# Sample index scores interleaved with the prompt's, and a different order of the threshold searches, in a one-core decoder layer

## The chip, the core and the metric

The kernel runs on one core of one Trainium2 chip, in fp32. The metric is the device time of one execution in microseconds (us), as the median of several runs. Five engines run side by side, each through its own list of instructions in order: TensorE (PE, with its weight loads listed as PEld), VectorE (DVE), ScalarE (ACT), GpSimd (POOL), and SyncE (SP), which only issues transfers. They meet at semaphores: an engine that waits holds everything queued behind the waiting instruction.

## The reference, cut to what matters

One decoder layer for two groups of requests: a prompt of 1024 tokens and 8 sample tokens with a cache of 2048 tokens each. Of attention, this matters here:

```python
def indexer_select(qi, wi, ki, q_pos, k_pos, n_top):
    s = jnp.einsum('bqhd,bld->bqhl', qi, ki) * IDX_DIM ** -0.5
    w = wi * IDX_HEADS ** -0.5
    score = jnp.einsum('bqh,bqhl->bql', w, jax.nn.relu(s))
    score = jnp.where((k_pos[None, :] <= q_pos[:, None])[None], score, -jnp.inf)
    return lax.top_k(score, n_top)[1]
# prompt: k, v of the selected keys, softmax with a position bias
# sample: the same over ki_past = cache_idx_k[page_table] and one new key
# h = x + merge(pool branch, attention, sigmoid gates) @ w_out, then RMSNorm and SwiGLU FFN
```

There are 4 index heads (`IH`) of 64 elements (`HD`), `n_top` is 256 in both groups, and the prompt's queries come in 8 blocks of 128.

## The kernel before

All code is written out engine by engine; the order on each engine is the order of the program text, and no scheduler moves anything. The part before the feed-forward network goes through these stages, by the name of the TensorE line that does each:

- **Natural projections** (L464, L468) with their transposes (L477): k, v, index queries and index keys of all 9 token tiles. ScalarE copies results out and sends them to memory (`natural_out`).
- **Prompt index scores** (L500). Blocks 0 and 1 of 128 queries need no selection, so blocks 2 to 7 are scored, each with 4 heads: 24 units n of 1 or 2 matmuls of up to 512 columns, in PSUM banks 4 to 7. ScalarE applies the relu (L1023) into one of two buffers `rl`, and VectorE weights and sums (L1293, L1296) into `SC`. A unit n waits for the relu of n-2.
- **Sample index scores.** The 8 sample queries are spread into `ZI` (L508, L511, L1028 to L1037). Then, for each sample b, GpSimd gathers the cached index keys (L832, ring `kid` of two, in the same storage as `rl`), TensorE transposes them (L519), ScalarE copies them to `kidT` (L1045), and TensorE multiplies (L523, and L525 for the new key), accumulating in banks 2 and 3. After all 8: the heads are joined (L531, L533), the result transposed (L535) and copied to `SS` (L1058), which raises `ss_ready`.
- **u and q projections** (L540): 8 slabs of three chunks (c = 0, 1, 2) of 344 tokens, 24 chunks, written as two hardware loops. GpSimd computes the windowed sums of the pooling branch after the first 12 chunks (L872 to L895, "the mixer").
- **Sample key logits** (L594, L581), with the sample's tie sums (L567, L568) at step `TIES_AT` = 9 of 16; then the sample mask is added (L606 to L611) and `S_ready` raised; then the pooling matmuls (L624).
- **Projection of the pooling branch** (L687, 24 chunks `x`), with pieces of the sample's softmax and values between chunks. `transpose_max` (L631) stands ahead of chunk 0 and waits for the row maximum that VectorE writes into `smx` (L1420). ScalarE's `high_slab(1)` (L1125) at chunk 21 waits for `mask_ready` = `NSEL` = 6, that is for all six selection masks.
- **Gates** (L714), **prompt attention** (L730 to L765), then output projection and feed-forward (L1673, L108, ...), with their own helper.

VectorE meanwhile finds for each row the value of its 256th largest score by bisection on the bits, 32 rounds per search: `count` (L1343) counts the scores at or above the threshold, `update` (L1311, L1314) sets the next bit. Before, it does: blocks 2 and 3 together; then the sample with blocks 4 and 5 (slice `FIRST`, each round with a fold over lanes, L1372 to L1384); the masks of blocks 2 to 5 (`to_mask`, L1331 to L1340); the sample's ties (L1395 to L1409); then blocks 6 and 7, and inside that search, after round `SAMPLE_AT` = 8, the sample's maximum and weights (L1415 to L1437); last the masks of blocks 6 and 7.

Of the kernel before, what the change touches and what calls it, by code (L numbers as in the profile page):

```python
# [16 lines left out]
P = 128  # L17
# [62 lines left out]
def decoder_layer(nc, x_prompt, x_sample, cache_k, cache_v, cache_idx_k, state_pool, page_table, ln1, w_in,  # L80
# [30 lines left out]
    with ExitStack() as outer:  # L111
# [49 lines left out]
        with ExitStack() as ctx:  # L161
# [3 lines left out]
            def sem(name):  # L165
                return sem_in(ctx, name)
# [131 lines left out]
            consts_made = sem("consts_made"); poolw_in = sem("poolw_in"); upto_made = sem("upto_made")  # L298
# [8 lines left out]
            kid_in = [sem(f"kid_in{b}") for b in range(2)]  # L307
# [7 lines left out]
            KT_ready = sem("KT_ready"); KT_evac = sem("KT_evac"); KT_used = sem("KT_used"); S_ready = sem("S_ready"); S_evac = sem("S_evac"); S_filled = sem("S_filled")  # L315
# [15 lines left out]
            U_ITEMS, Q_ITEMS = 4, 4  # L331
            N_CONST_DMA = 2 + 1 + NB
# [108 lines left out]
            def _(pe):  # L441
# [50 lines left out]
                n = 0  # L492
                for i in range(FIRST_TOPK, NBLK):
                    for h in range(IH):
                        half = slice(h % 2 * HD, h % 2 * HD + HD)
                        if n >= 2:
                            pe.wait_ge(relu_done, n - 1)
                        for c0 in range(0, lens[i], 512):
                            w = min(512, lens[i] - c0)
                            last = mm(ps[:, 4 + 2 * (n % 2) + c0 // 512, 0:w], qiT[half, h // 2, tile_cols(i)],  # L500
                                      kiT[half, c0:c0 + w], start=True, stop=True)
                        last.then_inc(idx_ready, 1)
                        n += 1


                pe.wait_ge(qid_ready, 1)
                for h in range(IH):
                    last = tr(ps[:, 0, h * NB:(h + 1) * NB], qid[:, h, :, :].rearrange("p f d -> p (f d)"), ident[0:NB, 0:NB])  # L508
                last.then_inc(zi_ready, 1)
                pe.wait_ge(zw_made, 2)  # L510
                mm(ps[0:64, 1, 0:NB], zw[:, :], ident[0:NB, 0:NB], start=True, stop=True).then_inc(zi_ready, 1)  # L511
                pe.wait_ge(zi_copied, 1)
                pe.wait_ge(relu_done, n)
                for b in range(NB):
                    pe.wait_ge(kid_in[b % 2], 16 * (b // 2 + 1))
                    if b:
                        pe.wait_ge(kidT_evac, b)
# [1518 lines left out]
```

## Time and profile before

| | us |
|---|---|
| median of three runs | 1769.74 (1765.91 to 1772.0) |
| span of the profiled execution | 1768.4 |
| TensorE busy in it | 1669.3 |
| VectorE busy in it | 777.9 |
| ScalarE busy in it | 478.8 |
| GpSimd busy in it | 444.5 |

The profiled execution shows one run in detail. Busy times are sums over all stages, while each stage has its own limit, so the stage from 130 to 510 us, which the change touches, has to be read by itself: which engine waits, for what, and what that holds up.

### The profile page before, as it was taken

Reading aid. Unit: us, or ns where it says so; the run is one execution under the profiler, and the core shown is the slowest. Engines: PE = TensorE matmul, PEld = TensorE weight load, DVE = VectorE, ACT = ScalarE, POOL = GpSimd, SP = SyncE. Lnnn points to the kernel's source line nnn. Section 1 sums busy time; section 2 is a strip of 40 time slices with the busy share of each in tenths; the row PEclk is TensorE's granted clock in tenths of the full one; section 3 lists DMA queues with packets and bytes.
Section 4 is the critical chain, followed back from the end, with each engine's and each line's share of the span. In section 5 each row is a group of like instructions: output and inputs, shape, how many; then the busy total and the mean of one; then the engine's idle time right before and its main releaser. Section 6 shows DMA issues by size and latency. Waiting matters only on the chain.

```text
span 1768.4 us, 25675 instructions
## 1 busy us (share of the span) xinstructions
PE 1669.3 (94%) x10060; PEld 1423.2 (80%) x10060; DVE 777.9 (44%) x1927; ACT 478.8 (27%) x923; POOL 444.5 (25%) x379
## 2 busy tenths in 40 slices
PE   7997799889979998899999999999999999999997
PEld 4544366556569766688899899999999999999996
DVE  2215999976940176412154442332322323323315
ACT  2114201354342365421143412112112121121113
POOL 3000106322324432111111332232232232222220
PEclk9996899999989899999999999999999999999999
DMA  5500511254821000222301321111111111111002
GB/s 175 107 21 15 182 36 38 94 204 135 265 77 48 13 2 21 67 58 60 96 24 37 91 76 49 48 47 47 47 46 39 35 49 44 47 47 47 0 1 108
DMA packets 115843, 116.95 MB, mean 66 GB/s; under 512 B 17439, under 2 KB 104111, under 8 KB 112686
## 3 DMA queue, kind: packets, MB, share of 16 engines
q1 hardware_dynamic: 102471, 73.74, 14.0%
q0 software_dynamic: 5312, 39.33, 7.0%
q10 hardware_dynamic: 7982, 2.83, 0.6%
q8 instruction: 51, 0.84, 0.2%
q14 instruction: 27, 0.21, 0.0%
HBM read 107.66 MB, written 8.45 MB: 66 GB/s over the span
## 4 chain that ended last, share of the span: by engine, by line
PE 56%; DVE 1%; ACT 1%; DMA 0%; issue 0%; DVEq 0%; ACTq 0%
PE banks L108 52%; PE banks L1673 3%; DMA out_dram<-yo 0%; DVE yo L1997 0%; PE banks L1662 0%; ACT XH L1830 0%; DVE rinv L1962 0%; ACT junk L1904 0%; ACT sH L1823 0%; ACT resid L1827 0%; PE banks L1765 0%; PE banks L1711 0%; DVE gated L1917 0%; ACT fst L1906 0%; ACT rinv L1874 0%
## 5 line engine op out<-in xcount | busy, mean ns | idle before, releaser
L108 PE MATMUL banks<-hnH,wH 128*128 128x344 f32 x1056 | 338.7, 321 | 3.8 <-DVE sg L1971 3.8
L108 PE MATMUL banks<-hnH,wL 128*128 128x344 f32 x1056 | 337.4, 320 | 0.0
L1795 POOL TENSOR_TENSOR wL<-w_raw,wH 128x1024 fp32r<-128x1024 f32 (+1 forms) x55 | 155.8, 2851 | 204.2 <-ACT wH L1854 203.8
L108 PEld LDWEIGHTS banks<-hnH,wH 128*128 128x128 f32 x1056 | 198.9, 188 | 4.4 <-issue 4.3
L108 PEld LDWEIGHTS banks<-hnH,wL 128*128 128x128 f32 x1056 | 198.8, 188 | 0.0
L1985 DVE TENSOR_TENSOR resid<-resid,banks 128x344 f32<-128x344 f32 x264 | 135.1, 513 | 107.2 <-PE banks L108 107.2
L1343 DVE TENSOR_SCALAR_CACHE_REDUCE pta<-SC,thr 128x384 uint8<-128x384 f32 (+2 forms) x192 | 176.1, 942 | 4.6 <-POOL SC L839 2.5
L108 PE MATMUL banks<-aH,wH 128*128 128x344 f32 x528 | 169.3, 321 | 1.6 <-DVE resid L1985 1.6
L108 PE MATMUL banks<-aH,wL 128*128 128x344 f32 x528 | 169.7, 321 | 0.0
L108 PE MATMUL banks<-hnL_lo,wH 128*128 128x344 f32 x528 | 169.0, 320 | 0.0
L108 PE MATMUL banks<-aL,wH 128*128 128x344 f32 x528 | 168.5, 319 | 0.0
L108 PE MATMUL banks<-hnL_hi,wH 128*128 128x344 f32 x528 | 168.4, 319 | 0.0
L1801 POOL TENSOR_TENSOR aL<-ha,aH 128x344 fp32r<-128x344 f32 x66 | 61.4, 932 | 331.3 <-ACT aH L1882 331.3
L108 PE MATMUL banks<-XH,sH 128*128 128x344 f32 x384 | 123.8, 322 | 1.5 <-DVE gated L1917 1.5
L1975 DVE TENSOR_TENSOR ha<-banks,rinv 128x344 f32<-128x344 f32 x66 | 34.1, 517 | 206.1 <-PE banks L108 206.1
L108 PE MATMUL banks<-XH,sL 128*128 128x344 f32 x384 | 122.6, 319 | 0.0
L108 PE MATMUL banks<-XL,sH 128*128 128x344 f32 x384 | 122.5, 319 | 0.0
L1854 ACT ACTIVATE wH<-w_raw 128x1024 fp32r<-128x1024 f32 (+1 forms) x55 | 64.8, 1218 | 192.3 <-PE banks L108 192.3
L540 PE MATMUL banks<-hT,big 128*128 128x344 f32 x384 | 114.3, 461 | 0.7 <-ACT I L1058 0.7
L1971 DVE TENSOR_TENSOR sg<-banks,rinv 128x344 f32<-128x344 f32 x66 | 34.1, 517 | 172.4 <-PE banks L108 172.1
L540 PEld LDWEIGHTS banks<-hT,big 128*128 128x128 f32 x384 | 74.3, 194 | 39.9 <-issue 2.1
L1882 ACT ACTIVATE aH<-ha 128x344 fp32r<-128x344 f32 x66 | 32.5, 492 | 252.0 <-DVE ha L1978 252.0
(295 smaller groups left out, 2987.1 us busy)
## 6 DMA issues: line engine op xcount, KB each, us to landing
w_raw<-in_w_gate_up_dram SPq DMA_DIRECT2D x44, 512.0 KB, 4.1
w_raw<-in_w_down_dram SPq DMA_DIRECT2D x11, 1024.0 KB, 4.9
big<-in_w_in_dram SPq DMA_DIRECT2D x12, 512.0 KB, 3.9
W<-in_x_prompt_dram SPq DMA_DIRECT2D x8, 512.0 KB, 6.8
slab_raw<-in_w_in_dram SPq DMA_DIRECT2D x8, 512.0 KB, 4.4
x_nat<-in_x_prompt_dram SPq DMA_DIRECT2D x8, 512.0 KB, 4.2
slab_raw<-in_w_out_dram SPq DMA_DIRECT2D x8, 512.0 KB, 3.9
out_dram<-yo SPq DMA_DIRECT2D x8, 512.0 KB, 2.6
```

Source lines behind the costliest of these rows:

```text
L108: last = nc.tensor.matmul(out, w_cols(w, k), x_cols(x, k), start=(k == 0 and j == 0), stop=(k == nk - 1 and j == 2))
L540: last = mm(ps[:, bank, 0:CH], big[:, s, k, :], hT[:, k, c * CH:(c + 1) * CH], start=k == 0, stop=k == KD - 1)
L1343: V.tensor_scalar(at_least[:, c, 0:lens[i]], scs[i], thrF[:, col_of[i]:col_of[i] + 1], None, ALU.is_ge, ALU.add, accum_out=into).then_inc( ...
L1673: last = mm(ps[:, 3 + c, 0:CH], ap_w[:, s, k, :], qT[:, k, chunk(c)], start=k == 0, stop=k == 3)
L1795: gp.tensor_tensor(wL[p], w_raw[p], f32(wH[p]), ALU.subtract).then_inc(w_lo, 1)
L1801: gp.tensor_tensor(aL[:, f, chunk(c)], ha[:, n % 2, :], f32(aH[:, f, chunk(c)]), ALU.subtract).then_inc(act_lo, 1)
L1854: A(wH[PARTS[a]], w_raw[PARTS[a]], ACT.Copy).then_inc(w_hi, 1)
L1882: A(aH[:, f, chunk(c)], ha[:, n % 2, :], ACT.Copy).then_inc(act_hi, 1)
L1971: V.tensor_tensor(sg[:, n % 2, :], ps[:, 2 * (n % 2), 0:CH], rinv[c], ALU.mult).then_inc(g_scaled, 1)
L1975: V.tensor_tensor(ha[:, n % 2, :], ps[:, 2 * (n % 2) + 1, 0:CH], rinv[c], ALU.mult).then_inc(u_scaled, 1)
L1985: V.tensor_tensor(resid[:, m, chunk(c)], resid[:, m, chunk(c)], ps[:, 4 + n % 4, 0:CH], ALU.add).then_inc(y_done, 1)
```

## The change

TensorE: the sample's index-score steps move between the prompt's 24 units. After unit 1 the sample queries are spread; after every third unit come the scores of the previous sample and the transposes of the next. The new-key matmuls all come at the end. The two hardware loops of the projections are written out; the head join goes behind chunk 1, the transpose behind chunk 2, and chunk 4 is preceded by the wait for `ss_ready`. `TIES_AT` goes from 9 to 1.

GpSimd: the gathers of `kid` go to a ring of four in the storage of `qT`, which is free at that time; four start during the natural projections, the others one by one beside the causal fills of the prompt scores. ScalarE follows TensorE's order.

VectorE: the search of the sample with blocks 4 and 5 now comes first, then blocks 2 and 3 with the sample's ties settled inside it after round `TIES_IN` = 11, then the four masks, then blocks 6 and 7 as before.

```diff
-            kid = W[:, 0:2048].rearrange("p (b n) -> p b n", b=2)
+            kid = qT[:, :, :].rearrange("p a n -> p (a n)")[:, 0:4 * 1024].rearrange("p (b n) -> p b n", b=4)
-            TIES_AT, SAMPLE_AT = 9, 8
+            TIES_AT, TIES_IN, SAMPLE_AT = 1, 11, 8
 # tensor
-                pe.wait_ge(relu_done, n)
-                for b in range(NB):
-                    pe.wait_ge(kid_in[b % 2], 16 * (b // 2 + 1))
...
+                for n in range(PROMPT_UNITS):
+                    prompt_scores(n)
+                    if n == 1:
+                        spread_sample_queries()
+                    b, r = divmod(n, 3)
+                    if r == 2:
+                        if b:
+                            sample_scores(b - 1)
+                        transpose_sample_keys(b)
+                sample_scores(NB - 1)
+                pe.wait_ge(relu_done, PROMPT_UNITS)
...
-                pe.wait_ge(ss_ready, 1)
-                for first, per, at in ((0, 16, 0), (U_ITEMS, 32, 32)):
-                    with pe.Fori(0, 2) as it:
...
+                for x in range(3 * (U_ITEMS + Q_ITEMS)):
+                    if x == 4:
+                        pe.wait_ge(ss_ready, 1)
+                    slab_chunk(x)
+                    if x == 1:
+                        join_sample_heads()
+                    if x == 2:
+                        transpose_sample_scores()
+                    if x == 3 * U_ITEMS:
+                        transpose_state()
+                        transpose_last_u()
 # gpsimd
-                            pool.wait_ge(relu_done, IH * (NBLK - FIRST_TOPK))
-                            pool.wait_ge(score_step, IH * (NBLK - FIRST_TOPK))
...
+                pool.wait_ge(nat_ready, NT - 2)
+                for b in range(4):
+                    load_kid(b)
...
+                for i in range(FIRST_TOPK, NBLK):
+                    if i - FIRST_TOPK + 4 < NB:
+                        load_kid(i - FIRST_TOPK + 4)
+                    hide_later_keys(i)
 # scalar
+                copy_sample_queries()
+                for n in range(PROMPT_UNITS):
+                    relu_scores(n)
+                    if n == 1:
+                        copy_spread_queries()
+                    if n and n % 3 == 0:
+                        copy_sample_keys(n // 3 - 1)
+                copy_sample_keys(NB - 1)
 # vector
-                dve.wait_ge(causal_done, 2)
-                bisect_pair(slice(3, 5), (2, 3), 0, 0)
                 dve.wait_ge(causal_done, NSEL)
                 dve.wait_ge(ss_ready, 1)
                 FIRST = slice(SAMPLE, 3)
...
+                bisect_pair(slice(3, 5), (2, 3), 3 * BITS, 2 * BITS + 1)
                 for k, i in enumerate((2, 3, 4, 5)):
                     to_mask(k, i)
...
+                dve.wait_ge(mask_ready, 4)
                 bisect_pair(slice(5, 7), (6, 7), 5 * BITS, 4 * BITS + 2)
```

On TensorE, where the prompt scores of block 2 begin, before (`I` holds index queries and keys; the sample's steps come only 24 units later, as the second piece shows):

```order
L500 MATMUL banks<-I 128x384 x4
L500 MATMUL banks<-I 128x512 x5
L500 MATMUL banks<-I 128x128
...
L500 MATMUL banks<-I 128x512 x8
L508 MATMUL banks<-ident,small 128x8 x4
L511 MATMUL banks<-ident,zw 64x8
L519 MATMUL banks<-ident,W 128x128 x8
L523 MATMUL banks<-W,ZI 64x512 x2
L525 MATMUL banks<-I,ZI 32x1
```

The same place in the changed kernel (`ident,qT` are the transposes of a sample's cached keys, `W,ZI` its scores):

```order
L502 MATMUL banks<-I 128x384 x2
L509 MATMUL banks<-ident,small 128x8 x4
L512 MATMUL banks<-ident,zw 64x8
L502 MATMUL banks<-I 128x384
L521 MATMUL banks<-ident,qT 128x128 x8
L502 MATMUL banks<-I 128x384
L502 MATMUL banks<-I 128x512 x2
L527 MATMUL banks<-W,ZI 64x512 x2
L521 MATMUL banks<-ident,qT 128x128 x8
L502 MATMUL banks<-I 128x512 x3
```

Each sample's 8 transposes and 2 score matmuls now stand between units of the prompt.

On TensorE, at the end of the sample's scores and the start of the projections, before:

```order
L525 MATMUL banks<-I,ZI 32x1
L531 MATMUL banks<-wsel,W 128x8 x16
L533 MATMUL banks<-rsn,wselx 128x1
L535 MATMUL banks<-ident,I 128x128
L546 UNCONDITIONAL_BRANCH
L546 ISA
L551 ISA
L540 MATMUL banks<-hT,big 128x344 x8
```

and in the changed kernel:

```order
L543 MATMUL banks<-I,ZI 32x1 x8
L555 MATMUL banks<-hT,big 128x344 x16
L562 MATMUL banks<-wsel,qT 128x8 x16
L564 MATMUL banks<-rsn,wselx 128x1
L555 MATMUL banks<-hT,big 128x344 x8
L568 MATMUL banks<-ident,I 128x128
L555 MATMUL banks<-hT,big 128x344 x80
```

The join and the transpose, on which `SS` depends, moved behind two and three chunks of the projection.

On VectorE, what follows the prompt's scores, before (`cntA` belongs to the search of blocks 2 and 3, `lane_cnt` to the sample's):

```order
L1349 TENSOR_SCALAR W<-rowid 128x8 x2
L1343 TENSOR_SCALAR pta,cntA<-SC,thr 128x384
L1343 TENSOR_SCALAR pta,cntA<-SC,thr 128x512
L1311 TENSOR_SCALAR rej<-cntA 128x2
L1314 SCALAR_TENSOR_TENSOR thr<-rej,thr 128x2
```

and in the changed kernel:

```order
L1392 TENSOR_SCALAR W<-rowid 128x8 x2
L1413 TENSOR_SCALAR I,lane_cnt<-I,thr 128x129
L1386 TENSOR_SCALAR pta,I<-SC,thr 128x640
L1417 STREAM_TRANSPOSE I<-lane_cnt 128x32
L1419 TENSOR_REDUCE lane_tot<-I 128x2
L1386 TENSOR_SCALAR pta,I<-SC,thr 128x768
```

The first search is now the one that reads `SS`; the number of rounds, masks and other VectorE instructions is unchanged.

## Rows read from the trace of the kernel before

**Rows 1.** The page: each engine's busy us, share of the span, instructions.

```profile
span 1768.4 us, 25675 instructions
PE 1669.3 (94%) x10060; PEld 1423.2 (80%) x10060; DVE 777.9 (44%) x1927; ACT 478.8 (27%) x923; POOL 444.5 (25%) x379
```

**Rows 2.** Waits, 150 to 700 us: who waited for whom: us in total, times, longest.

```profile
ACT gH L1125 <- DVE SC L1340: 14.9, 1, 14.9
...
PE banks L675 <- ACT ZI L1135: 10.4, 1, 10.4
...
DVE I L1395 <- PE banks L568: 8.0, 1, 8.0
```

**Rows 3.** Timeline, where the masks end: start us, busy us, operation, [idle before].

```profile
494.37 0.61 PE L667 MATMUL banks<-vN,ZI 8*32 8x256 f32 x2
...
501.40 1.23 DVE L1340 SCALAR_TENSOR_TENSOR SC<-pta 128x1024 f32<-128x1024 uint8 x1
502.72 1.06 ACT L1125 ACTIVATE gH<-big 128x1024 fp32r<-128x1024 f32 x1 [14.87 <-DVE SC L1340]
```

**Rows 4.** Timeline, DVE and PE around the sample's maximum.

```profile
402.61 1.22 DVE L1420 TENSOR_REDUCE smx<-I 128x2 f32<-128x1026 f32 x1
...
409.06 0.27 PE L631 MATMUL banks<-ident,smx 128*2 128x128 f32 x1 [0.64 <-ACT UD L1106]
...
409.37 0.28 DVE L1424 TENSOR_REDUCE ZI<-banks 2x32 f32<-2x128 f32 x1 [5.55 <-PE banks L631]
```

**Rows 5.** Timeline of DVE, rounds of the first two searches (one L1311 each).

```profile
172.85 0.61 DVE L1343 TENSOR_SCALAR_CACHE_REDUCE pta<-SC,thr 128x384 uint8<-128x384 f32 x1 [2.48 <-POOL SC L839]
...
231.08 0.17 DVE L1311 TENSOR_SCALAR rej<-I 128x3 int32<-128x3 f32 x1
...
269.56 0.17 DVE L1311 TENSOR_SCALAR rej<-I 128x3 int32<-128x3 f32 x1
...
272.77 0.17 DVE L1311 TENSOR_SCALAR rej<-I 128x3 int32<-128x3 f32 x1
...
282.81 2.31 DVE L1381 COPY I<-lane_tot 128x32 f32<-128x32 f32 x1
...
347.46 0.17 DVE L1311 TENSOR_SCALAR rej<-I 128x3 int32<-128x3 f32 x1
```

**Rows 6.** Timeline of PE: prompt scores, sample scores, join, projections.

```profile
131.51 0.92 PE L500 MATMUL banks<-I 64*128 64x384 f32 x4 [0.42 <-DVE I L1242]
...
150.41 3.63 PE L500 MATMUL banks<-I 64*128 64x512 f32 x8 [0.31 <-ACT W L1023]
154.24 3.99 PE L500 MATMUL banks<-I 64*128 64x512 f32 x8 [0.20 <-ACT W L1023]
...
161.37 2.79 PE L500 MATMUL banks<-I 64*128 64x512 f32 x8 [0.20 <-ACT W L1023]
164.47 2.90 PE L500 MATMUL banks<-I 64*128 64x512 f32 x8 [0.30 <-ACT W L1023]
...
182.28 1.10 PE L519 MATMUL banks<-ident,W 128*128 128x128 f32 x8
184.49 1.93 PE L523 MATMUL banks<-W,ZI 128*64 128x512 f32 x4 [1.11 <-ACT W L1045]
...
213.48 1.95 PE L531 MATMUL banks<-wsel,W 32*128 32x8 f32 x32 [1.61 <-ACT rsn L1049]
...
217.25 58.56 PE L540 MATMUL banks<-hT,big 128*128 128x344 f32 x192 [0.66 <-ACT I L1058]
```

**Rows 7.** Busy us by engine in stretches of 3 us, then PEclk, DMA.

```profile
132.00:135.00 3.00, 2.23 (x10) 1.10 (x7) 1.57 (x3) 1.75 (x4) 0.00 (x0) 0.86 0.00 0
...
156.00:159.00 3.00, 2.64 (x8) 1.07 (x5) 0.79 (x2) 1.37 (x2) 0.00 (x0) 0.66 0.00 0
...
219.00:222.00 3.00, 3.00 (x7) 1.69 (x6) 2.79 (x13) 0.00 (x0) 0.00 (x0) 0.50 0.00 0
222.00:225.00 3.00, 3.00 (x10) 2.00 (x9) 2.79 (x11) 0.00 (x0) 0.00 (x0) 0.85 0.01 3
```

More of the change, by code:

```diff
@@ L491, in _ @@
                 pe.wait_ge(natT_evac, NT)
-                n = 0
-                for i in range(FIRST_TOPK, NBLK):
-                    for h in range(IH):
[L495 to L503, printed above, removed]
@@ L506, in _, with prompt_scores @@
[L506 to L512, printed above, removed]
-                pe.wait_ge(relu_done, n)
-                for b in range(NB):
-                    pe.wait_ge(kid_in[b % 2], 16 * (b // 2 + 1))
-                    if b:
+                def prompt_scores(n):
+                    i, h = divmod(n, IH)
+                    i += FIRST_TOPK
+                    half = slice(h % 2 * HD, h % 2 * HD + HD)
+                    if n >= 2:
+                        pe.wait_ge(relu_done, n - 1)
+                    for c0 in range(0, lens[i], 512):
+                        w = min(512, lens[i] - c0)
+                        last = mm(ps[:, 4 + 2 * (n % 2) + c0 // 512, 0:w], qiT[half, h // 2, tile_cols(i)],
+                                  kiT[half, c0:c0 + w], start=True, stop=True)
+                    last.then_inc(idx_ready, 1)
@@ new lines, in _, with slab_chunk @@
+                last.then_inc(sidx_used, 1)
+                def slab_chunk(x):
+                    n, c = divmod(x, NCH)
+                    if c == 0:
+                        pe.wait_ge(big_in[n % 2], 16 * (n // 2 + 1) if n < U_ITEMS else 32 + 32 * ((n - U_ITEMS) // 2 + 1))
+                    if x >= 6:
+                        pe.wait_ge(uq_evac, x - 5)
+                    for k in range(KD):
+                        last = mm(ps[:, x % 6, 0:CH], big[:, n % 2, k, :], hT[:, k, chunk(c)], start=k == 0, stop=k == KD - 1)
+                    last.then_inc(uq_ready, 1)
@@ new lines, in transpose_state, with transpose_last_u @@
+                def transpose_state():
+                    pe.wait_ge(st_in, 16)
+                    for g in range(NG):
+                        last = tr(ps[:, 6, g * 120:(g + 1) * 120], st_nat[:, g * P:(g + 1) * P], ident[0:120, 0:120])
+                    last.then_inc(stT_ready, 1)
+                def transpose_last_u():
+                    pe.wait_ge(uq_evac, 3 * U_ITEMS)
+                    for g in range(NG):
+                        last = tr(ps[0:POOLBUF + NB, 7, g * P:(g + 1) * P], U[:, g, 16 + SEQ - POOLBUF:16 + TOK], ident[:, :])
+                    last.then_inc(uT_ready, 1)
@@ L1042, in _, with copy_sample_keys @@
+                def copy_sample_keys(b):
                     act.wait_ge(kid_used, b + 1)
+                    if b == 0:
+                        act.wait_ge(natT_ready, NT)
+                        for w in range(2):
+                            act.wait_ge(nat_out[w], 48 * len(range(w, NT, 2)))
                     if b >= 2:
```

226 lines of the change are left out of this document (110 added, 116 removed).

## The prediction

> **What bounds the kernel now.** The page says TensorE: 1669.3 of 1768.4 us [rows 1]. That is a mean over stages, and the change touches only 130 to 510 us, so I read that stretch for waits that reach TensorE. The list of waits has one: 10.4 us before L675, released by ScalarE, which had itself waited 14.9 us for VectorE's last mask [rows 2]. The timeline shows the same: TensorE is done with L667 at 494.37 + 0.61, the last mask ends at 501.40 + 1.23 = 502.6, and only then does `high_slab(1)` run on ScalarE, with the value copies that TensorE needs queued behind it [rows 3]. So at 502 us the bound is not TensorE but VectorE's chain of searches and masks. Follow that chain backwards. It has another meeting with TensorE at the sample's maximum: VectorE writes `smx` from 402.61 to 403.8, TensorE reaches `transpose_max` (L631) only at 409.06, and VectorE waited 5.5 us for that [rows 4]. Before that it waited 8.0 us for the tie sums [rows 2], and it started its first round at 172.85 [rows 5]. Hence two chains, nearly equal in length: TensorE's is late at 409 by 5.3 us, VectorE's is late at 502 by 7.6 us. Whatever is taken from TensorE ahead of 409 pays only if VectorE's chain gets shorter too, and what decides that is when VectorE can start and what it waits for.
>
> **TensorE's front part, which gets shorter.** Before, scores of the prompt start at 131.51 and the projections at 217.25 [rows 6], 85.7 us. In the changed kernel the same matmuls run with the waits filled. At the full clock the last pairs of 1024-column units are 164.47 - 161.37 = 3.10 us apart, 1.51 ns a column; the 24 units have 4 x (384 + 512 + 640 + 768 + 896 + 1024) = 16896 columns, so 25.6 us. A sample costs 1.10 for its transposes and 1.87 or so for its scores [rows 6], 8 x 2.9 = 23.2 us. Spreading the queries, the last copy of `kidT`, which nothing covers, and the eight new-key matmuls add some 3 us. Together 52 us, at the earliest 131.5 + 52 = 183.5, a little less where waits of the prompt's units are now filled: 182. But the clock was not full there. It is 0.86 in 132 to 135 on its way to 0.50, the lower level of 1.2 GHz, and 0.66 in 156 to 159 on its way back to 1.00 (2.4 GHz) [rows 7]; a pair of 1536 columns took 154.24 - 150.41 = 3.83 us then, 2.5 ns a column [rows 6]. Nearly 25 us went at that level. When the projections started at 217.25 with TensorE never idle, it was 0.50 in 219 to 222 and already 0.85 in 222 to 225, so some 6 us [rows 7]. With the sample's steps between the units the stretch is denser than before and looser than the projections, so I take a low stretch of 10 to 15 us, between the two, nearer the dense one. Each low microsecond does about half the work, so it adds 5 to 7 us: the projections start at T = 189. Bounds: 182 with no low stretch, 199 with one that lasts until 170. TensorE's gain here is 217 - 189 = 28 us.
>
> The gathers cost TensorE nothing: four are issued during the natural projections, and each later slot is refilled at least six units ahead of its use. On GpSimd they stand ahead of the causal fills, which nobody needs before all scores are done. `qT` is written only from chunk 12 of the projections on, long after its last use as ring. The removed hardware loops had no visible gap: 192 rows in 58.56 us, 4.88 a chunk [rows 6].
>
> In the changed order GpSimd's gathers and fills fall beside VectorE's two-input score sums. By the Trainium skill, "SBUF — State Buffer", section "SBUF: two separate sides", VectorE and GpSimd have one port pair in common, held for a whole instruction, and an operation with two SBUF inputs can be shut out by a GpSimd one. By that rule four gathers of the length of one each 1 us and six fills could put, as an estimate, about 5 us into the score loop, and the forecast below would be 1798; I keep my value, since VectorE is busy for only 1.57 and 0.79 of 3 us there [rows 7].
>
> **VectorE's chain, which gets later.** This is the term that decides. The search that now comes first needs `SS`. Its join stands behind chunk 1, its transpose behind chunk 2: two chunks 9.8, join 1.95 and its copy and the wait 0.3, chunk 2 4.9, transpose and copy 0.8 (the chunk and the join by [rows 6], the copies estimated), so `ss_ready` comes at T + 17.8 = S, about 207. VectorE is done with the scores when TensorE is, and then has nothing to do for some 20 us. Before, it started at 172.85 [rows 5]. So it starts 34 us late.
>
> What it gets back: the 8.0 us wait for the ties goes away [rows 2], because the tie sums are made at the start of the key logits and used inside the second search. From the first round to the end of `smx` it was 403.8 - 172.85 = 231.0, less 8.0 is 223.0 us of work [rows 4, 5]. The rounds are the same and only change places; 32 rounds of each search, none removed. The part of it that depends on its neighbours is GpSimd's mixer: a round of the sample's search takes 272.77 - 269.56 = 3.21 us, 31 of them would be 99.5, but 347.46 - 231.08 = 116.4 passed, 16.9 more, because small operations stretch beside the mixer, such as a lane copy of 32 elements that took 2.31 us [rows 5]. The mixer comes after chunk 11, about T + 61 to T + 108, and the sample's search runs from T + 18 to T + 138, so it again lies wholly beside it, and I keep the 16.9. Whether it collides a little more or less: +-5 us for the range.
>
> So `smx` is ready at S + 223.0 = 430, and TensorE's `transpose_max` starts then instead of at 409.06. TensorE itself is there much earlier, even with a wait of some 10 us for the first search at the tie sums (it reaches them near 318, the search ends near S + 120 = 327), by about 390 to 395. It now waits some 35 us in front of L631. This wait is new, and behind it stand all 24 chunks of L687, the sample's softmax and its values.
>
> From L631 to the last mask it was 502.6 - 409.06 = 93.6 us [rows 3, 4], and nothing in it changes, but for the clock: after its long wait TensorE restarts at the lower level. The two chunks that VectorE's next steps wait for take 4.8 us at the full clock; a low stretch of 4 to 6 us adds 2 to 3, I take 2.5. The last mask ends at S + 223.1 + 93.6 + 2.5 = S + 319.2, so 526 instead of 502.6: the shift is S - 183.4 = 23.6 us. TensorE, at chunk 23, still arrives before that (7.6 us of slack less the low stretch), so its own lost time there costs nothing more. Behind this point both kernels do the same work in the same order, so the shift is the end's. The sum against the profiled execution: 1768.4 + 23.6 = 1792.0; the median stands 1.3 above that span, so **1793 us**.
>
> **The rivals.** (a) *The clock returns at once and the mixer disturbs less.* T = 182, S = 200, shift 16; with 2.5 less for the restart and 5 less of contention about 9 us: 1779. This is the lower end of my range and the same mechanism. (b) *The clock stays low through the whole stage*, as it did for nearly 25 us before. Everything at 2.5 ns a column, and a sample at twice 2.9 us, gives 42 + 46 + 6 = 94 us, T about 225, S about 243 to 247, shift 60: 1830. Against it: even before, with gaps of 0.2 to 0.3 us at each pair, it came back within 156 to 159 [rows 6, 7]. (c) *Faster: VectorE's chain is shorter than I count, and TensorE's gain passes through.* The point is S = 183.4: only if `ss_ready` comes before that does the end move forward, or if as much goes out of VectorE's 223 us. The one thing there that could go is the mixer's 16.9 us; without it, with T = 182 and no restart cost, the shift is 16.6 - 16.9 - 2.5 = -3 us: 1767; and if VectorE had to wait for nothing at either meeting, TensorE's 28 us and the 10.4 of L675 would both be gained: 1731. Against it: the same two engines do the same operations beside each other, and S below 183.4 would want the front part done in 34 us where its bare work is 52. (d) *The change does not fill the gaps*: the units wait for relus and copies of each other (ScalarE gets eight more copies in the loop), T is 205, shift 40: 1809. ScalarE was busy for 1.75 and 1.37 of 3 us there [rows 7], so this would be a matter of latencies, not of load.
>
> **How the numbers follow.** The chain as summed, with its bounds for the low stretch and the contention: 0.80, 1779 to 1808. Rival (b) and the worse half of (d): 0.07. Rival (c), TensorE's gain passing in part or whole: 0.08. Something that cancels to nothing: 0.05. The range is 1779 to 1808: S from 200 to 218 and +-5 for the contention, and some 2 in 10 outside. A measurement of this kernel can tell some 0.3% (5.3 us) from no change. So slower 0.87, same 0.05, faster 0.08.
>
> **What would show it.** In the profile of the changed kernel: the projections' first chunk starts at 189 (182 to 199), with the clock back at 1.00 by 150; VectorE idle from about 190 to 207, released by ScalarE's copy into `SS`; no wait of VectorE for the tie sums; a wait of TensorE of 5 to 20 us at the tie sums and of 30 to 40 us before the transpose of `smx`, released by VectorE's maximum; the last mask at 526 with TensorE again waiting a few us for ScalarE behind it; everything behind it the same but later by 24. The prediction is wrong if VectorE's first round starts before 190, if its work up to `smx` is far from 223 us, or if TensorE does not wait at the maximum.

## The result and the profile after

The changed kernel takes **1794.01 us** (median of 4 runs, 1792.62 to 1795.21); the kernel before, timed beside it, 1770.87 us (median of 4). The ratio is estimated at 1.0145, 95% interval 1.0112 to 1.0178 (the quotient of the two medians, 1.0131, lies inside it): slower by 1.3 to 1.5%. 1793 was forecast, with a range of 1779 to 1808. Every ratio below is such an estimate against the kernel before, timed beside the kernel in question. Over all these comparisons single executions of the kernel before took 1760.2 to 1778.7 us, with a mean granted clock of 0.985 in the shortest and 0.972 in the longest, so a difference of a few us between two profiles can be the clock's alone.

The page of the kernel after, its span and the engines' busy time, as [rows 1]:

```profile
span 1790.9 us, 25584 instructions
PE 1659.0 (93%) x10060; PEld 1416.3 (79%) x10060; DVE 776.7 (43%) x1927; ACT 477.8 (27%) x923; POOL 443.1 (25%) x379
```

TensorE is busy for 10 us less than before and the span is 22.5 us longer: what was saved came back as waiting, and more than that. The lines have moved: the projections are L555 (before L540), the tie sums L598 (L567), `transpose_max` L662 (L631), the new-probability matmuls L673, the first matmul that needs the last mask's release L706 (L675), VectorE's masks L1383 (L1340), `high_slab(1)` L1168 (L1125).

The list of waits of the kernel after, 120 to 620 us, as [rows 2] (who waited for whom: us in total, times, longest):

```profile
PE banks L662 <- DVE smx L1464: 37.1, 1, 37.1
...
DVE I L1413 <- ACT I L1111: 22.5, 1, 22.5
...
PE banks L598 <- DVE I L1432: 16.3, 1, 16.3
...
ACT gH L1168 <- DVE SC L1383: 13.4, 1, 13.4
...
DVE e8p L1475 <- ACT I L1194: 9.5, 1, 9.5
...
PE banks L706 <- ACT ZI L1178: 8.7, 1, 8.7
```

Before, TensorE had one wait of this size in the stretch, 10.4 us. Now it has 37.1, 16.3 and 8.7. VectorE's 22.5 us are the wait for `SS`. The timeline of TensorE and VectorE puts the places (start us, busy us, operation, [idle before]); this answers [rows 3 to 6]:

```profile
178.75 1.55 PE L502 MATMUL banks<-I 64*128 64x512 f32 x3 [1.10 <-ACT W L1056]
...
187.18 9.52 PE L555 MATMUL banks<-hT,big 128*128 128x344 f32 x32
...
205.89 0.35 DVE L1413 TENSOR_SCALAR_CACHE_REDUCE I<-I,thr 128x129 f32<-128x129 f32 x1 [22.50 <-ACT I L1111]
...
429.07 1.22 DVE L1464 TENSOR_REDUCE smx<-I 128x2 f32<-128x1026 f32 x1
430.44 0.37 PE L662 MATMUL banks<-ident,smx 128*2 128x128 f32 x1 [37.13 <-DVE smx L1464]
...
522.75 1.22 DVE L1383 SCALAR_TENSOR_TENSOR SC<-pta 128x1024 f32<-128x1024 uint8 x1
526.75 1.01 PE L706 MATMUL banks<-odd_head,ZI 128*128 128x2 f32 x4 [8.74 <-ACT ZI L1178]
```

The projections start 30 us earlier than before (187.18 against 217.25), yet VectorE starts 33.0 us later (205.89 against 172.85), the maximum comes 26.5 us later, and the last mask 21.3 us later (523.97 against 502.63). L706 is 21.35 us later than its equal was (505.40), and that is the end's shift but for 1.1 us.

Busy us by engine in short stretches of the kernel after, then the granted clock (PEclk), DMA share, GB/s, as [rows 7]:

```profile
132.00:135.00 3.00, 2.90 (x17) 1.74 (x14) 1.46 (x3) 1.85 (x7) 0.00 (x0) 0.88 0.00 0
135.00:138.00 3.00, 2.85 (x9) 0.98 (x7) 0.20 (x1) 0.52 (x2) 0.96 (x1) 0.55 0.14 18
138.00:141.00 3.00, 2.98 (x7) 0.82 (x8) 1.85 (x3) 1.87 (x3) 0.29 (x1) 1.00 0.46 157
...
430.00:434.00 4.00, 3.56 (x7) 2.22 (x8) 0.79 (x3) 0.00 (x0) 0.00 (x0) 0.50 0.00 0
434.00:438.00 4.00, 4.00 (x14) 2.43 (x13) 0.00 (x0) 0.99 (x4) 0.00 (x0) 0.92 0.00 0
...
530.00:533.00 3.00, 3.00 (x12) 3.00 (x12) 1.79 (x4) 2.90 (x8) 0.00 (x0) 0.50 0.23 69
```

The clock was low (0.55) for one of these stretches at the start, and again after the wait of 37.1 us, until about 434. The last 1.1 us of the 22.5 lie here too: at 530 to 533, 3.3 to 6.3 us behind the start of L706, it is still at 0.50. In the kernel before it was 0.90 in 509 to 512, 3.6 to 6.6 us behind the start of L675:

```profile
509.00:512.00 3.00, 3.00 (x19) 3.00 (x19) 1.78 (x4) 2.87 (x8) 0.00 (x0) 0.90 0.14 40
```

### The profile page after: what moved, and what is told of

Read it like the earlier page. It is cut to its first block, busy times and chain, and to the rows that moved or that the text cites. A ratio compares the mean times of both kernels' runs of the same rounds, so it can differ in the third digit from the quotient of the medians.

```text
span 1790.9 us, 25584 instructions
## 1 busy us (share of the span) xinstructions
PE 1659.0 (93%) x10060; PEld 1416.3 (79%) x10060; DVE 776.7 (43%) x1927; ACT 477.8 (27%) x923; POOL 443.1 (25%) x379
## 4 chain that ended last, share of the span: by engine, by line
PE 55%; DVE 1%; ACT 1%; DMA 0%; issue 0%; DVEq 0%; ACTq 0%
PE banks L108 52%; PE banks L1718 3%; DMA out_dram<-yo 0%; DVE yo L2042 0%; PE banks L1707 0%; ACT XH L1875 0%; DVE rinv L2007 0%; ACT junk L1949 0%; ACT sH L1868 0%; ACT resid L1872 0%; PE banks L1810 0%; PE banks L1756 0%; DVE gated L1962 0%; ACT fst L1951 0%; ACT rinv L1919 0%
## 5 line engine op out<-in xcount | busy, mean ns | idle before, releaser
L1386 DVE TENSOR_SCALAR_CACHE_REDUCE pta<-SC,thr 128x640 uint8<-128x640 f32 (+2 forms) x192 | 176.1, 942 | 2.2
L555 PE MATMUL banks<-hT,big 128*128 128x344 f32 x384 | 113.5, 458 | 0.0
L555 PEld LDWEIGHTS banks<-hT,big 128*128 128x128 f32 x384 | 73.5, 192 | 38.3 <-issue 1.4
L108 PEld LDWEIGHTS banks<-aH,wH 128*128 128x128 f32 x528 | 99.1, 188 | 1.8 <-DVE resid L2030 1.8
```

The source lines that it names most:

```text
L108: last = nc.tensor.matmul(out, w_cols(w, k), x_cols(x, k), start=(k == 0 and j == 0), stop=(k == nk - 1 and j == 2))
L555: last = mm(ps[:, x % 6, 0:CH], big[:, n % 2, k, :], hT[:, k, chunk(c)], start=k == 0, stop=k == KD - 1)
L1386: V.tensor_scalar(at_least[:, c, 0:lens[i]], scs[i], thrF[:, col_of[i]:col_of[i] + 1], None, ALU.is_ge, ALU.add, accum_out=into).then_inc( ...
```

## The experiments

**Theory A** is the prediction's: the time follows from VectorE's chain (first round, work, waits up to the last mask), and the new waits of TensorE are its symptoms. **Theory B**: TensorE's own waits cost the time, since behind them it is short of work or clock. **Theory C**, where a text names it, is the special rival of that run.

### Only VectorE's order put back

The changed TensorE order is kept; blocks 2 and 3 are searched first again, the ties settled behind the four masks, the tie sums at step 9.

```diff
-            TIES_AT, TIES_IN, SAMPLE_AT = 1, 11, 8
+            TIES_AT, TIES_IN, SAMPLE_AT = 9, 99, 8
...
+                dve.wait_ge(causal_done, 2)
+                bisect_pair(slice(3, 5), (2, 3), 0, 0)
                 dve.wait_ge(causal_done, NSEL)
...
-                bisect_pair(slice(3, 5), (2, 3), 3 * BITS, 2 * BITS + 1)
                 for k, i in enumerate((2, 3, 4, 5)):
                     to_mask(k, i)
+                settle_sample_ties()
```

> The changed kernel with VectorE's old order (blocks 2 and 3 searched first, ties settled behind the four masks, TIES_AT 9); the interleaved scores stay. Theory A (VectorE's chain sets the end, and it starts when its first search may start): it starts at about 184.5 instead of 205.9, its work to the sample's maximum is 223 to 224.5 us, so the maximum is ready at about 408, TensorE waits some 20 us for it, and the last mask ends at about 501 to 502, where before it was 502.6. Time 1768 to 1773, the kernel before within 0.3%. Theory B (the interleaving itself costs time, by its gathers, copies and clock, and the order of the searches is secondary): still 1785 or more.

Measured: 1769.26 us, ratio 1.0005 (0.9981 to 1.0028). The timeline of this kernel:

```profile
406.37 1.22 DVE L1467 TENSOR_REDUCE smx<-I 128x2 f32<-128x1026 f32 x1
407.74 0.37 PE L662 MATMUL banks<-ident,smx 128*2 128x128 f32 x1 [10.51 <-DVE smx L1467]
...
502.15 1.22 DVE L1383 SCALAR_TENSOR_TENSOR SC<-pta 128x1024 f32<-128x1024 uint8 x1
506.15 1.01 PE L706 MATMUL banks<-odd_head,ZI 128*128 128x2 f32 x4 [9.43 <-ACT ZI L1178]
```

The whole loss is gone, and nothing is gained: TensorE has its projections 28 us earlier (189.39) and stands 17.75 us at the tie sums and 10.5 at the maximum. The last mask ends at 503.37, against 502.63 before. VectorE's chain, not TensorE's, holds the end. Why this chain gains nothing either, though it no longer waits 8.0 us for the tie sums and 5.5 at the maximum, its first round tells:

```profile
185.51 0.61 DVE L1386 TENSOR_SCALAR_CACHE_REDUCE pta<-SC,thr 128x384 uint8<-128x384 f32 x1
```

Before, it started at 172.85. With the sample's steps between the prompt's units, the prompt's last scores come later, and VectorE starts 12.7 us later; its wait at `e8p` is 9.7 us instead of 7.5 besides.

### Only VectorE's order in the kernel before

```diff
-            TIES_AT, SAMPLE_AT = 9, 8
+            TIES_AT, TIES_IN, SAMPLE_AT = 1, 11, 8
...
-                dve.wait_ge(causal_done, 2)
-                bisect_pair(slice(3, 5), (2, 3), 0, 0)
...
+                bisect_pair(slice(3, 5), (2, 3), 3 * BITS, 2 * BITS + 1)
                 for k, i in enumerate((2, 3, 4, 5)):
                     to_mask(k, i)
```

> The kernel before with only VectorE's new order (sample with blocks 4 and 5 first, TIES_AT 1, ties settled inside the search of blocks 2 and 3). Theory A: the first round waits for ss_ready, which comes at 217 there, 11 us later than the 205.9 of the changed kernel, so the end is 11 us later than the changed kernel's: 1805, 35 us above the kernel before. Theory B (the order of the searches is secondary): within 10 us of the kernel before, 1780 at most.

Measured: 1808.1 us, ratio 1.0236 (1.0188 to 1.0283). VectorE's first round:

```profile
217.04 0.35 DVE L1372 TENSOR_SCALAR_CACHE_REDUCE I<-I,thr 128x129 f32<-128x129 f32 x1 [46.71 <-ACT I L1058]
```

The new order alone costs 34 us of span (1802.4 against 1768.4; the profiled execution is the shortest of its four, and by the medians it is 38 to 42 us, more than the 35 that I expected). The new TensorE order alone costs nothing; together it is 22.5, because the latter brings `SS` 11 us earlier. VectorE starts 44.2 us later here (217.04 against 172.85), and the end moves by less, since its waits for TensorE at the tie sums and the maximum go.

### The head join ahead of the projections

```diff
+                join_sample_heads()
+                transpose_sample_scores()
                 for x in range(3 * (U_ITEMS + Q_ITEMS)):
...
-                    if x == 1:
-                        join_sample_heads()
-                    if x == 2:
-                        transpose_sample_scores()
```

On ScalarE, the copies of chunks 0 and 1 move behind the copy into `SS`.

> The changed kernel with the join of the sample's heads and its transpose ahead of chunk 0 of the projections instead of behind chunks 1 and 2. TensorE then idles some 3 us there, uncovered. Theory A: ss_ready comes 5 us after the last sample score, near 192.5 instead of 205.9; the maximum and the last mask come 13 us earlier: 1781. Theory B (TensorE's own work sets the end): 1797, 3 us more.

Measured: 1779.81 us, ratio 1.0064 (1.0041 to 1.0087). VectorE's first round starts at 193.22, 12.7 us earlier than in the kernel after; the last mask ends 10.9 us earlier (513.10); the span is 12.3 us shorter. Each microsecond of `ss_ready` was worth about one at the end. TensorE's wait at the maximum grew meanwhile, from 37.1 to 39.0 us, without harm.

### More work for TensorE ahead of the maximum

If TensorE's waits cost nothing, some 28 us of idle multiplications ahead of `transpose_max` should leave the kernel after alone, and should lengthen the kernel before, whose slack there is small.

```diff
+                for z in range(48):
+                    mm(ps[:, 3, 0:CH], ident[:, :], aP[:, 0, 0:CH], start=True, stop=True)
                 transpose_max()
```

> The changed kernel with 48 more matmuls of 344 columns (about 29 us of TensorE) into an unused bank, right ahead of the transpose of the sample's maximum. Theory A: TensorE waits 37 us there for VectorE, so the added work fits into the wait: 1794, or 1792 because TensorE's clock is then not low when it goes on. Theory B (TensorE's own work sets the end): 1823.

> The same 48 matmuls at the same place in the kernel before. Theory A: TensorE was the late one there (VectorE waited 5.5 us for it), so all of the 29 us reach the end: 1799, between 1796 and 1801. Theory B (TensorE has slack there in this kernel as well): 1770 to 1780.

Measured: 1795.32 us in the kernel after (ratio 1.0159, 1.0113 to 1.0204), and 1793.97 us in the kernel before (1.0152, 1.0096 to 1.0209). TensorE at the maximum of the first, and VectorE's wait for the same transpose in the second (list of waits):

```profile
431.24 0.37 PE L662 MATMUL banks<-ident,smx 128*2 128x128 f32 x1 [5.43 <-DVE smx L1466]
```

```profile
DVE ZI L1426 <- PE banks L631: 32.9, 1, 32.9
```

The same work (28.0 us in both profiles) costs at most 2.5 us of span in one kernel (1793.4 against 1790.9; the medians differ by 1.3) and 25.8 us in the other. Theory A stands, though the kernel before came out 5 us under the 1799 that I expected: L631 moved by 25.7 us (409.06 to 434.75), not by 29. One more thing is in these two, the restart. Busy us and granted clock behind the maximum, in the first and in the second:

```profile
431.00:435.00 4.00, 3.76 (x8) 2.32 (x9) 0.67 (x3) 0.00 (x0) 0.00 (x0) 0.50 0.00 0
```

```profile
431.00:435.00 4.00, 4.00 (x16) 2.60 (x15) 0.00 (x0) 0.00 (x0) 0.00 (x0) 1.00 0.00 0
```

With 5.4 us of waiting left in front of L662 the clock is at its lower level behind it, as after 37 us, and VectorE's wait for `e8p` is 9.9 us; without a wait the clock stays at 1.00 and the wait is 7.5 us, as in the kernel before. So the short wait costs about the same 2 us as the long one (9.9 and 9.5 against 7.5), and the 1792 that I had allowed for a clock that stays up was wrong.

### GpSimd's windowed sums taken away

Most of the mixer's two-input operations run on 8 elements instead of a thousand, so the pooling branch isn't computed. What VectorE and TensorE do is unchanged.

```diff
-                        did(gp.tensor_tensor(pool_tmp[:, b, lo:16 + SEQ], src[:, lo:16 + SEQ], src[:, lo - lag:16 + SEQ - lag], ALU.add))
+                        did(gp.tensor_tensor(pool_tmp[:, b, 0:8], U[:, g, 16:24], U[:, g, 24:32], ALU.add))
...
-                    did(gp.tensor_tensor(Dp[:, g, 0:SEQ], Dp[:, g, 0:SEQ], U[:, g, 16:16 + SEQ], ALU.subtract))
+                    did(gp.tensor_tensor(pool_tmp[:, b, 16:24], U[:, g, 16:24], cfix[:, 0:8], ALU.subtract))
```

> The changed kernel without most of GpSimd's windowed sums: of the wide operations of each group only one of 1024 columns is left (2.8 us), the others work on 8 columns, so the pooling branch is not computed. Theory A: the search of the sample, which took 17 us longer than its 32 bare rounds, loses most of that (four wide operations of 18 are left, 3 to 4 us), and since VectorE's chain sets the end, all of it shows: 1781, with the first search 13 us shorter. Theory B (the long rounds have another cause, or the end is set elsewhere): 1794.

Measured: 1776.88 us, ratio 1.0057 (1.0031 to 1.0083); `smx` starts at 413.30 instead of 429.07. VectorE's groups by shape, 206 to 428 us (count | busy us, mean ns | idle before), in the kernel after:

```profile
L1422 DVE COPY I<-lane_tot 128x32 f32<-128x32 f32 x32 | 15.9, 498 | 0.0
L1357 DVE SCALAR_TENSOR_TENSOR thr<-rej,thr 128x3 int32<-128x3 int32 x31 | 10.3, 333 | 1.1
L1354 DVE TENSOR_SCALAR rej<-I 128x3 int32<-128x3 f32 x32 | 8.3, 258 | 1.1
```

and with the small mixer:

```profile
L1354 DVE TENSOR_SCALAR rej<-I 128x3 int32<-128x3 f32 x32 | 6.7, 210 | 1.1
...
L1422 DVE COPY I<-lane_tot 128x32 f32<-128x32 f32 x32 | 6.4, 201 | 0.0
L1357 DVE SCALAR_TENSOR_TENSOR thr<-rej,thr 128x3 int32<-128x3 int32 x31 | 5.0, 162 | 1.1
```

Three small operations of each round give back 9.5 + 5.3 + 1.6 = 16.4 us. That is the 16.9 us that the prediction took for the contention, and it moves the end by 15.8 us (spans 1790.9 and 1775.1). I had expected 13 us and 1781: the four wide one-input operations that remained cost less than the 3 to 4 us I gave them.

### The sample's three steps spread over rounds

`sample_max`, `sample_negmax` and `sample_weights` stand together after round 8 of the last search, and VectorE waits inside them for TensorE and ScalarE (9.5 us at `e8p`). Here the rounds go on between them: maximum after round 8, negated maximum after 9, weights after 14, and in a second kernel after 12.

```diff
                         if blocks == (6, 7) and r == SAMPLE_AT:
                             sample_max()
+                        if blocks == (6, 7) and r == SAMPLE_AT + 1:
                             sample_negmax()
+                        if blocks == (6, 7) and r == SAMPLE_AT + 6:
                             sample_weights()
```

> The changed kernel with the sample's three VectorE steps set apart in the search of blocks 6 and 7: the maximum after round 8, its negative after round 9, the weights after round 14, so that VectorE goes on counting while TensorE and ScalarE work for it. Theory A: the waits of 9.5, 1.4 and 0.6 us go, the last mask ends at 512.6 instead of 524.0; the maximum itself is no earlier, so TensorE then arrives at its last wait at about 519, later than the masks, and the gain is cut to some 7 us: 1787. Theory C (the wait for the masks is not what TensorE waits for at the end of the stage): 1794.

> The split of e6_split_sample with the weights of the sample's scores computed after round 12 instead of round 14. In e6 TensorE was held 5.35 us at the new-probability matmuls (L673), and the stage from the maximum to the last unit took 96.4 us against 87.6 in the kernel after. Theory A (that hold is the late weights and nothing else): the hold at L673 falls to 1.5 us or less, the stage takes about 88 us, the last mask ends near 512 and the first matmul that waits for it stands near 518; time about 1786. Theory C (the stage is longer for another reason than the late weights, such as VectorE's own order in it): the hold stays over 4 us and the time stays at 1792.

Measured: 1792.0 us (1.0141, 1.0092 to 1.0190; its four executions 1789.4 to 1797.6, so no clear difference from the kernel after) and 1783.92 us (1.0085, 1.0056 to 1.0114). TensorE in the first, then in the second:

```profile
444.93 0.38 PE L673 MATMUL banks<-ident,e8p 32*8 32x32 f32 x4 [5.35 <-DVE e8p L1477]
...
525.03 0.61 PE L706 MATMUL banks<-odd_head,ZI 128*128 128x2 f32 x4 [1.02 <-ACT ZI L1178]
```

```profile
443.22 0.28 PE L673 MATMUL banks<-ident,e8p 32*8 32x32 f32 x4
...
520.59 0.78 PE L706 MATMUL banks<-odd_head,ZI 128*128 128x2 f32 x4 [1.02 <-ACT ZI L1178]
```

I expected 1787 of the first and missed. The masks came as early as they should (509.91, with `SS` 3.0 us earlier than in the kernel after), but the weights came 5.35 us too late for TensorE, which then became the bound: it reached L706 at 525. Two rounds earlier, TensorE isn't held, and L706 comes at 520.6 although this execution's `SS` was 3.5 us later. Once the masks are out of the way, the end is held by TensorE's own work behind the maximum, 89.5 us from L662 to L706.

### Old order, spread steps, and rounds between the scores

The experiments point to a kernel: TensorE's new order (it is 28 us ahead), VectorE's old one (it starts early), the sample's steps early in the last search and spread, and the ties asked for when they are wanted. From the first experiment's kernel, with the three steps spread as in the last one:

```diff
-            TIES_AT, TIES_IN, SAMPLE_AT = 9, 99, 8
+            TIES_AT, TIES_IN, SAMPLE_AT = 13, 99, 1
...
                     to_mask(k, i)
-                settle_sample_ties()
+                    if k == 0:
+                        settle_sample_ties()
```

> The changed kernel with VectorE's old order, tie sums at step 13 of the key logits and settled behind the first mask, and the sample's maximum, negative and weights after rounds 1, 2 and 7 of the last search. Theory A: VectorE starts at 184.5 and never waits until the last mask, which ends at 490 instead of 502.6 in the kernel before; TensorE has its maximum at 388 and reaches its last wait at 475, so it waits 15 us: 1757.5, 12 below the kernel before. Theory C (TensorE's other waits take up the gain): 1765 or more.

Measured: 1758.57 us, ratio 0.9957 (0.9934 to 0.9979). The last mask ends at 491.98, and TensorE stands for it 11.9 us at L706: VectorE's chain is still the bound. So the next step uses VectorE's idle time between the scores of the prompt, for 8 of the 32 rounds of blocks 2 and 3.

```diff
                         n += 1
+                        if n in (12, 15, 18, 21):
+                            early_rounds(2)
...
-                dve.wait_ge(causal_done, 2)
-                bisect_pair(slice(3, 5), (2, 3), 0, 0)
+                early_rounds(BITS - early[0])
+                settle(slice(3, 5), 2 * BITS)
```

> The previous kernel with the first eight rounds of the search of blocks 2 and 3 done between the score units (two each after units 11, 14, 17 and 20), where VectorE waits 3 us each time for TensorE. Theory A: 8 x 1.73 = 13.8 us of the chain move into these gaps, of which 2 to 4 are lost to later scores: the last mask ends at 479, 1747. Theory C (VectorE's rounds push the relus and with them TensorE's scores back by as much): 1757 as without them.

Measured: 1754.52 us, ratio 0.9913 (0.9885 to 0.9941). The rounds cost the scores nothing: the projections start at 186.08, and at 185.92 in a kernel without such rounds whose clock was 1.00 there as well. But the last mask ended at 483.53 and not at 479, since the tie sums were now asked for too late:

```profile
356.70 0.29 DVE L1452 COPY I<-banks 128x129 f32<-128x129 f32 x1 [9.18 <-PE banks L599]
```

The next kernel takes the tie sums at step 10 instead of 13, and the weights after round 5 instead of 7.

```diff
-            TIES_AT, TIES_IN, SAMPLE_AT = 13, 99, 1
+            TIES_AT, TIES_IN, SAMPLE_AT = 10, 99, 1
...
-                        if blocks == (6, 7) and r == SAMPLE_AT + 6:
+                        if blocks == (6, 7) and r == SAMPLE_AT + 4:
```

> e9_early_rounds with the ties asked for three rounds earlier (10 instead of 13) and the weights of the sample's scores after round 5 instead of 7. In e9 VectorE stood 9.18 us at the tie sums and TensorE 5.88 us at L673. Theory A (both are waits of order, which disappear when what they wait for is asked for earlier): VectorE's tie wait falls under 1 us, the last mask ends near 474, the matmul that waits for it stands near 478 and the time is about 1744 (1740 to 1748). Theory C (TensorE's own work is by then the bound: the tie sums can't come earlier since its queue is full): VectorE still waits 5 us or more and the time stays at 1750 to 1755.

Measured: 1748.33 us, ratio 0.9893 (0.9848 to 0.9938), where 1744 was expected. Its timeline:

```profile
348.46 0.29 DVE L1452 COPY I<-banks 128x129 f32<-128x129 f32 x1 [1.24 <-PE banks L599]
...
380.45 0.28 DVE L1486 TENSOR_REDUCE ZI<-banks 2x32 f32<-2x128 f32 x1 [3.88 <-PE banks L662]
...
479.03 1.22 DVE L1369 SCALAR_TENSOR_TENSOR SC<-pta 128x1024 f32<-128x1024 uint8 x1
```

8 us were gained at the ties and 5 of them given back: 3.9 to TensorE at the maximum (it comes there by its own work, with 0.64 us of idle), 1.0 to ScalarE. The last mask ends at 480.25, where I had expected 474. The last kernel moves the maximum one round back, the negated maximum two rounds behind it, and puts two more rounds between the scores.

```diff
-            TIES_AT, TIES_IN, SAMPLE_AT = 10, 99, 1
+            TIES_AT, TIES_IN, SAMPLE_AT = 10, 99, 2
...
-                        if n in (12, 15, 18, 21):
+                        if n in (9, 12, 15, 18, 21):
...
-                        if blocks == (6, 7) and r == SAMPLE_AT + 1:
+                        if blocks == (6, 7) and r == SAMPLE_AT + 2:
```

> e11_ties_and_weights with the sample's row maximum one round later (after round 2 instead of 1), its negated maximum two rounds behind it (instead of one), the weights after round 6 instead of 5, and one more pair of rounds of blocks 2 and 3 between the scores, after unit 8. In e11 the last mask no longer gained what the tie wait had cost: VectorE stood 3.88 us for TensorE at the maximum (L662), 1.04 us for ScalarE, and TensorE waited 17.9 us for the masks at L706. Theory A (the masks' chain on VectorE is the bound, and those two waits are of order): both waits fall below 1.5 us together, two rounds more go into VectorE's idle time, the last mask ends near 473 instead of 480, TensorE still reaches L662 near 380 and waits some 11 us at L706; time about 1742 (1739 to 1746). Theory C (the extra rounds delay the prompt's scores and TensorE with them): the projections start 3 us later and the time stays at 1748.

Measured: 1745.08 us, ratio 0.9859 (0.9823 to 0.9895), the best of all. Both waits are gone, but the last mask ends at 478.09, not 473:

```profile
476.86 1.23 DVE L1369 SCALAR_TENSOR_TENSOR SC<-pta 128x1024 f32<-128x1024 uint8 x1
480.86 1.02 PE L706 MATMUL banks<-odd_head,ZI 128*128 128x2 f32 x4 [17.23 <-ACT ZI L1178]
```

The groups of one VectorE line in the last search (366 to 481 us), in the kernel before this one and in this one, show where part of it went:

```profile
L1340 DVE TENSOR_SCALAR rej<-cntA 128x2 int32<-128x2 f32 x32 | 7.8, 243 | 1.1
```

```profile
L1340 DVE TENSOR_SCALAR rej<-cntA 128x2 int32<-128x2 f32 x32 | 10.7, 335 | 1.1
```

That line stretched by 2.9 us more, while the other line of `update`, L1343, took 0.6 us less (5.6 against 6.2). That the rounds now fell on other moments of GpSimd's wide operations would explain it, but isn't shown for this run. Another part went at the front, where the projections started at 189.46 instead of 187.13 and the score loop ended later with them. That this comes from the two added rounds isn't shown either: a start of 189.39 was also seen without any round between the scores, at the same mean clock of 0.94. VectorE's chain is still the bound, since TensorE waits 17.2 us at L706 and not the 11 expected.

## Why the prediction was right, point by point

- **The bound and the chain.** Right, and shown from both sides: VectorE's order alone costs 34 us of span, TensorE's alone nothing, 12.7 us of earlier `SS` gave 12.3 at the end, and 28 us of added TensorE work cost at most 2.5 in the kernel after.
- **How near the number came is luck in part.** The span moved by 22.5 us where 23.6 was forecast. That is `SS` 1.1 us early, VectorE's work to the maximum 1.4 longer, the stretch from there to the last mask 2.5 shorter, and 1.1 more at the end: single terms were off by up to 2.5 us, with both signs.
- **The front part, T = 189.** Measured 187.18, but by errors of size that cancelled. The low stretch was put at 10 to 15 us and 5 to 7 of cost; the clock's mean over 131.6 to 187.2 was 0.97, which is 1.7 us. And the sum had bare work of 52 us in it and hardly a wait; TensorE was busy for 49.1 of the 55.6 us, the 1.7 of the low clock included, and stood the other 6.5, mostly for ScalarE's relus:

```profile
PE banks L502 <- ACT W L1056: 5.3, 7, 1.1
PE banks L527 <- ACT W L1081: 1.1, 1, 1.1
```

  So rival (d), that the gaps aren't all filled, held in a small way: up to 1.1 us in front of a prompt unit behind a sample's steps.
- **S = T + 17.8.** Measured 205.89 - 187.18 = 18.7; the clock was 0.69 and 0.74 in 198 to 204, around the join, which I hadn't counted; in two of the experiments' profiles with the clock at 1.00 there it is 17.0. VectorE's wait for it, forecast for about 190 to 207, lasts from 183.4 to 205.9: VectorE is done with the prompt's scores 3.8 us before TensorE is with the sample's last steps, and not at the same time.
- **VectorE's 223.0 us of work to the end of `smx`.** Measured 430.29 - 205.89 = 224.4. The contention with the mixer, kept at 16.9 though it met other rounds, was right: 16.4 us of it disappear with the mixer's wide two-input operations.
- **The wait for the ties gone, TensorE waiting instead.** Right: no such wait on VectorE, 16.3 us on TensorE at L598 (5 to 20 forecast, 10 in the working, since TensorE was there at 311.5 and not 318), and 37.1 at the maximum (30 to 40).
- **From L662 to the last mask, 93.6 + 2.5.** Measured 523.97 - 430.44 = 93.5. The restart is there: the clock was 0.50 in 430 to 434, and VectorE waited 9.5 us at `e8p` instead of 7.5, so 2.0 and not 2.5; the pair of kernels with more TensorE work shows the same step with and without the low clock. What offset it was 2.1 us less between `e8p` and the mask's end (83.1 against 85.2 us). They lie in the two small operations of `update`, which took 6.6 and 4.2 us in this stretch before and 5.1 and 3.5 after, beside GpSimd's `XL` operations; the prediction had no term for it. (One operation of the masks beside `gL` was stretched by about 2 us in each kernel, see the last section.)
- **The end.** The last mask 21.3 us later instead of 23.6, the span 22.5, since the clock came back later behind L706. The prediction had nothing change there.
- **The passage of the Trainium skill on "SBUF: two separate sides"** ("SBUF — State Buffer"), cited for the score loop with an estimate of 5 us: no sign of it there. VectorE's score sums took as long as in the kernel before, where no gather fell beside them (1285 ns each over 1024 columns and 618 ns over 384, in both), and rounds of VectorE placed right beside the last gathers took their usual time. Beside GpSimd's wide two-input operations the trace agrees with the rule: 16.4 us. In this case it bore on those and not on the gathers' issue.

## What to carry to other kernels

When two engines meet several times, write down for each meeting who is late and by how much; work taken from the one that is early buys nothing, and a reordering that starts the late one later costs its delay less the late one's own waits that go with it (here VectorE started 33.0 us later and the span grew by 22.5; with its order alone changed, 44.2 and 34). Before moving a consumer to the front, look at when its input is ready, and fill the idle time of the late engine with pieces of its longest job. After each gain find the new late one: here the bound went from VectorE to TensorE's hold by late weights, to the tie sums, to the maximum, and each cost a few us that the sum of the edit didn't have.

## What the runs showed of the hardware

- **Small VectorE operations beside wide GpSimd ones.** A copy of 32 elements takes 201 ns on the mean without the wide two-input operations and 498 with them, single ones up to 2.3 us, while the counts over 640 and 768 elements in the same rounds keep their 875 and 1003 ns. In the kernel with the small mixer four wide one-input GpSimd operations of 2.8 us each remained, and VectorE's stretch beside them was some 2 us at most in all.
- **Not every wide VectorE operation is spared.** The masks have an operation over 896 elements that writes bf16. In the kernel before it ran beside GpSimd's subtraction `gL` and ended 0.5 us behind it:

```profile
488.11 2.37 POOL L922 TENSOR_TENSOR gL<-big,gH 128x1024 fp32r<-128x1024 f32 x1
488.35 2.62 DVE L1332 TENSOR_SCALAR pta<-SC,thr 128x896 bf16<-128x896 f32 x1
```

  In the kernel after it ran before `gL` and took 0.68 us; there an operation on one element per partition met `gL` (511.17 to 514.56) and took 2.13 us instead of 0.16:

```profile
509.67 0.68 DVE L1375 TENSOR_SCALAR pta<-SC,thr 128x896 bf16<-128x896 f32 x1
...
512.44 2.13 DVE L1379 SCALAR_TENSOR_TENSOR tie_at<-below,pta 128x1 f32<-128x1 f32 x1
```

- **The same front part, three clocks.** Three kernels whose TensorE code is the same up to the projections reached them at 185.92, 187.18 and 189.39 us, with mean granted clocks of 1.00, 0.97 and 0.94 in 131.6 to 187.2. In the last the clock was 0.55 over 132 to 138, in the middle one 0.72. That is up to 3.5 us of difference between executions. The further chain inherits it only in part, since a low stretch can come at the join instead: with the projections at 187.18 `SS` was read at 205.89, with the projections at 189.39 (the kernel after with more TensorE work) at 206.41. Why the clock falls in one and not in the other stays open.
- **The clock behind a wait.** Behind a wait of TensorE of 5.4 us the clock stood at 0.50, as it did behind one of 37 us. Behind the last mask the same work starts again in both kernels, after 10.4 and 8.7 us of waiting; the clock was back at 0.90 in 509 to 512, 3.6 to 6.6 us behind the restart, in the kernel before, and still at 0.50 in 530 to 533, 3.3 to 6.3 us behind it, in the kernel after. That is the 1.1 us at the end of the sum, and why is open.
